# Pooling mixer: bands before the projection, channel groups, and router logits on column tiles

## The diff under test

The bands, scaled by the row norm (`scale_bands`), are multiplied with x directly: x is the stationary operand and the product comes out transposed, with channels on partitions (`pool_tokens(i, j)`, 144 columns wide so that 16 columns reach into the next block). The transposed copy of x, the broadcast `ffn_norm` and the separate band blocks for the previous tokens are no longer loaded; x is loaded first, over two queues. The projection, the sum, the transposes and the squares go by groups of 256 channels over all tokens. The logits are made with the router as a 32-column stationary operand on four column tiles, over 256 tokens at a time, copied to SBUF and summed by four small products. The normed rows are written by ScalarE with the row's scale alone, after the last norm is known; `ffn_norm` is applied where `x_in` is written. PE's overflow block is a loop on the chip and no longer unrolled.

```diff
 # sync: loads
-            load_pool_w(0); load_xT(0); load_pool_w(1); load_xT(1); load_xT(2)
-            bands; load_xT(3); ffnb
+            for i in (0, 2):
+                sp.dma_start(h[:, i, :], x[i * P:(i + 1) * P, :]).then_inc(x_loaded[i], 16)
+            sp.dma_start(ring[:, BAND, 0:2 * BAND_WIDTH], bands).then_inc(bands_loaded, 16)
+            ... pool_w in two halves
                 elif s == WP:
-                    sp.wait_ge(z_psum, NT)
+                    sp.wait_ge(mix_done, 2 * len(WINDOWS))
                 elif s == BAND:
-                    sp.wait_ge(mix_done, NT)
-                elif s == XT:
                     sp.wait_ge(logits_done, 1)
                 elif s == ROWS:
                     sp.wait_ge(rows_stored, 16 * NT)
 # scalar
+            scale_bands(2); scale_bands(3)
+            for j in range(0, ND, CPG):
+                copy_pooled(j)
+            copy_hT(0)
+            square_h(0, 0, 2)
+            copy_hT(2)
+            square_h(1, 2, 3)
+            copy_hT(4)
+            square_h(2, 3, 4)
+            square_root(3, 1, slice(0, NT))
+            copy_hT(6)
+            actv.wait_ge(logits_T_psum, 1)
+            actv.activation(logits_T[:, 0:T // 2], bank[0][:, 0:T // 2], ACT.Copy).then_inc(logits_T_ready[0], 1)
+            actv.wait_ge(rstd_ready, 3)
+            for i in range(NT):
+                actv.activation(rows[:, i, :], h[:, i, :], ACT.Copy, scale=rstd[:, 1, i:i + 1]).then_inc(r_ready, 1)
...
-                actv.activation(x_in[:, e % 2, 0:4, 0:places(e)], bank_of_rows(2, e), ACT.Copy).then_inc(x_in_ready[0], 1)
+                for j in range(4):
+                    ins = actv.activation(x_in[:, e % 2, j, 0:places(e)], bank_of_rows(2, e)[:, j, :], ACT.Copy,
+                                          scale=ffnn[:, j:j + 1])
+                ins.then_inc(x_in_ready[0], 1)
 # vector: bands 0 and 1 scaled, then pool_w scaled, then
+            for j in range(1, ND, CPG):
+                copy_pooled(j)
+            add_mixed(0)
+            add_mixed(1)
+            copy_hT(1)
+            add_mixed(2)
+            copy_hT(3)
+            add_mixed(3)
+            copy_hT(5)
+            copy_hT(7)
+            chain(rsqrt_mean(3, 1, slice(0, NT)))
-            norm_rows(0) ... norm_rows(3)
 # tensor
+            def pool_tokens(i, j):
+                n = P + REACH if i + 1 < NT else P
+                return pe.matmul(bank[j][:, i * P:i * P + n], h[:, i, j * P:(j + 1) * P],
+                                 scaled[:, i, j // CPG, 0:n], start=(i == 0), stop=(i == NT - 1),
+                                 skip_group_check=True)
+            def project(g):
+                pe.wait_ge(wp_ready, CPG * (g + 1))
+                for c in range(CPG):
+                    pe.wait_ge(pooled_ready[c], g + 1)
+                for i in range(NT):
+                    for c in range(CPG):
+                        j = CPG * g + c
+                        last = pe.matmul(bank[2 * g + i // 2][:, (i % 2) * GC:(i % 2 + 1) * GC],
+                                         pooled[:, j, i * P:(i + 1) * P], wp[:, j, :],
+                                         start=(c == 0), stop=(c == CPG - 1))
+...
+            def logits(a):
+                for c in range(CPG):
+                    pe.wait_ge(hT_ready[c], 2 * a + 2)
+                for b in range(2):
+                    for q in range(4):
+                        j = 4 * a + q
+                        last = pe.matmul(bank[b][q * ROUTER:(q + 1) * ROUTER, 0:T // 2], wr[:, j, :],
+                                         hT[:, j, b * (T // 2):(b + 1) * (T // 2)], start=(a == 0), stop=(a == 1))
+            # order: pool_tokens of blocks 0, 1, then of 2, 3; project 0, 1; transpose 0; project 2;
+            # transpose 1; project 3; transpose 2; logits(0); transpose 3; logits(1)
+            for b in range(2):
+                pe.wait_ge(logits_T_ready[b], 1)
+                for i in (2 * b, 2 * b + 1):
+                    last = pe.matmul(bank[6][:, i * NR:(i + 1) * NR], logits_T[:, i * P:(i + 1) * P],
+                                     cst[:, STACK:STACK + NR], start=True, stop=True)
+            last.then_inc(logits_done, 1)
...
-                for j in range(OV):
+                with pe.Fori(0, OV) as j:
```

More of the change, by code:

```diff
@@ L1 @@
+import itertools
 from contextlib import ExitStack
@@ L21 @@
 FAR_ROW = 2048
-BAND_NOW, BAND_PREV, BAND_FIRST, BANDS = 0, 4, 8, 12
+REACH = 16
+BAND_FIRST, BAND_NOW = 0, 1
+BAND_WIDTH = len(WINDOWS) * (P + REACH)
+ROUTER = 32
 IDENT, BEFORE, ONES, SLOT, HALF_SLOT = 0, 1, 2, 3, 4
@@ L27 @@
 DESC, TILE_NO, PAIR, TOKEN, UPPER = VEC, VEC + 16, VEC + 32, VEC + 40, VEC + 48
-CONSTS = VEC + 49
+STACK = VEC + 49
+CONSTS = STACK + ROUTER
 UNITS = 18
@@ L48, in shape_constants @@
 def shape_constants(E, T):
-    bands = np.zeros((P, BANDS, P), np.float32)
+    bands = np.zeros((P, 2, len(WINDOWS), P + REACH), np.float32)
     s, t = np.arange(P)[:, None], np.arange(P)[None, :]
@@ L56, in shape_constants @@
         now = ((s <= t) & (s > t - w)).astype(np.float32)
-        bands[:, BAND_NOW + g] = now / np.float32(w) - eye
-        bands[:, BAND_PREV + g] = (s - P > t - w) / np.float32(w)
-        bands[:, BAND_FIRST + g] = now / np.minimum(t + 1, w).astype(np.float32) - eye
+        bands[:, BAND_NOW, g, 0:P] = now / np.float32(w) - eye
+        bands[:, BAND_FIRST, g, 0:P] = now / np.minimum(t + 1, w).astype(np.float32) - eye
+        bands[:, :, g, P:] = ((s - P > t - w) / np.float32(w))[:, None, 0:REACH]
     c = np.zeros((P, CONSTS), np.float32)
@@ L74, in shape_constants @@
             c[:, TOKEN + k * (T // P) + i] = i * P + np.arange(P) - FAR_ROW
-    return bands.reshape(P, BANDS * P), c
+    return bands.reshape(P, 2 * BAND_WIDTH), c
 def unit_of(E, e, m, a):
@@ L86, in units_in_order, with build @@
     return sorted(every, key=lambda x: unit_of(E, *x))
-def build(nc, x, x_t, router, pool_w, pool_scale, ffn_norm, w_gate, w_up, w_down, final_norm, bands, consts,
+def build(nc, x, vectors, router, pool_w, pool_scale, w_gate, w_up, w_down, final_norm, bands, consts,
           out, G):
@@ L176, in build @@
         expert_no = sb("expert_no", [P, 16], I32)
-        WP, PSCALE, BAND, Z, XT, ROWS = 9, 10, 11, 12, 14, 16
+        ovalue_now = mask[:, 0:NT, 0:2]
+        WP, PSCALE, BAND, SCALED, XT, ROWS = 9, 10, 11, 12, 14, 16
         wp = ring[:, WP, :].rearrange("p (j d) -> p j d", j=ND)
         pscale = ring[:, PSCALE, 0:D]
[L182 to L185, removed]
+        band = ring[:, BAND, 0:2 * BAND_WIDTH].rearrange("p (n w) -> p n w", n=2)
+        wr = ring[:, BAND, 2 * BAND_WIDTH:2 * BAND_WIDTH + ND * ROUTER].rearrange("p (j n) -> p j n", j=ND)
+        logits_T = ring[:, BAND, 2 * BAND_WIDTH + ND * ROUTER:2 * BAND_WIDTH + ND * ROUTER + T]
+        scaled = ring[:, SCALED:SCALED + 2, :].rearrange("p u w -> p (u w)")[:, 0:NT * BAND_WIDTH]\
+            .rearrange("p (i g t) -> p i g t", i=NT, g=len(WINDOWS))
+        pooled = ring[:, XT:XT + 2, :].rearrange("p u w -> p (u w)").rearrange("p (j t) -> p j t", j=ND)
+        hT = pooled
         rows = ring[:, ROWS:ROWS + 2, :].rearrange("p u w -> p (u w)").rearrange("p (i d) -> p i d", i=NT)
-        ffnb = yrow[:, 0, :]
         PART, FNORM, PLAN = 6, 10, 11
@@ L203, in build @@
         x_loaded = [sem(f"x_loaded{i}") for i in range(NT)]
-        xT_loaded = [sem(f"xT_loaded{i}") for i in range(NT)]
         bands_loaded = sem("bands_loaded")
         pscale_loaded = sem("pscale_loaded")
-        ffnb_loaded = sem("ffnb_loaded")
+        wr_loaded = sem("wr_loaded")
         consts_loaded = sem("consts_loaded")
@@ L220, in build @@
         count_by_ready = sem("count_by_ready")
-        z_psum = sem("z_psum")
-        z_ready = sem("z_ready")
+        scaled_ready = [sem(f"scaled_ready{i}") for i in range(NT)]
+        pooled_psum = sem("pooled_psum")
+        pooled_ready = [sem(f"pooled_ready{c}") for c in range(2)]
         mix_done = sem("mix_done")
@@ L225, in build @@
         hT_psum = sem("hT_psum")
-        hT_ready = sem("hT_ready")
+        hT_ready = [sem(f"hT_ready{c}") for c in range(2)]
+        logits_T_psum = sem("logits_T_psum")
+        logits_T_ready = [sem(f"logits_T_ready{b}") for b in range(2)]
         r_ready = sem("r_ready")
@@ L328, in _ @@
         def _(sp):
-            def load_pool_w(a):
+            for i in (0, 2):
+                sp.dma_start(h[:, i, :], x[i * P:(i + 1) * P, :]).then_inc(x_loaded[i], 16)
+            sp.dma_start(ring[:, BAND, 0:2 * BAND_WIDTH], bands).then_inc(bands_loaded, 16)
+            for a in range(2):
                 half = slice(a * (ND // 2), (a + 1) * (ND // 2))
@@ L397, in _ @@
         def _(pool):
-            pool.dma_start(small[:, :], router).then_inc(small_loaded, 16)
+            pool.dma_start(small[:, :], vectors).then_inc(small_loaded, 16)
             pool.memset(table_in[:, :], 0.0).then_inc(table_in_cleared, 1)
@@ L402, in _ @@
```

(168 more changed lines are left out.)

76 lines of the change are left out of this document (25 added, 51 removed).

## The program it belongs to

```python
def rmsnorm(x, g):
    return x * rsqrt(mean(x * x, axis=-1) + EPS) * g

def pool_mixer(xn, w_pool, scale):          # windows 2, 4, 8, 16; 256 channels each
    for g, w in enumerate(POOL_WINDOWS):
        outs.append((upper - lower) / count[None, :, None] - xf[..., sl])  # trailing mean minus token
    y = einsum('bsgc,gcd->bsgd', stack(outs), w_pool).reshape(B, S, D)
    return y * scale

h = x + pool_mixer(rmsnorm(x, mix_norm), pool_w, pool_scale)
hn = rmsnorm(h, ffn_norm)
# router: logits of 4 groups and 16 experts from hn; top-1 group, top-2 experts in it
# expert e: (silu(hn @ w_gate[e]) * (hn @ w_up[e])) @ w_down[e], weighted and summed per token
h = h + hier_moe(hn, ...)
out = rmsnorm(h, final_norm)
```

## Where the time went without the edit

| | |
|---|---|
| Time, median of 3 (lowest, highest) | 344.14 us (344.11, 345.37) |
| Profiled execution: its own time, its span | 345.0 us, 343.2 us |
| TensorE (PE) busy | 302.2 us (88%) |
| VectorE (DVE), ScalarE (ACT), GpSimd (POOL) busy | 88.5, 68.9, 43.9 us |
| DMA moved | 126.16 MB, mean 368 GB/s |
| From 80 to 310 us: PE busy, DMA rate | 230.00 us of 230, 389 GB/s |
| From 6 to 54 us: DMA rate | 402 to 425 GB/s |
| Chain that ended last: PE, DMA, DVE | 82%, 8%, 7% |
| PE clock granted in forty slices, in tenths | 999999556999... to 787 at the end |

### Profiler output for the unedited kernel

The page is one execution under the profiler, slowest core; times in us unless marked ns, Lnnn a source line. Parts: engine busy times, 40 slices in busy tenths (PEclk is TensorE's granted clock), DMA queues, the critical chain, the costliest instruction groups (busy, mean ns, idle before and its releaser), DMA issues.

```text
span 343.2 us, 9551 instructions
## 1 busy us (share of the span) xinstructions
PE 302.2 (88%) x4283; PEld 246.4 (72%) x4283; DVE 88.5 (26%) x242; ACT 68.9 (20%) x153; POOL 43.9 (13%) x61
## 2 busy tenths in 40 slices
PE   0499995299999999999999999999999999998480
PEld 0288995179999999999999999999864454443120
DVE  0231456870020202020202020202021011102795
ACT  1253541101121212121212121211111111101241
POOL 4000011221020202020202020202021021101043
PEclk9999995569999999999999999999999999999787
DMA  7999999898999999999999999999999999994905
GB/s 245 402 418 424 419 423 419 347 329 312 346 388 347 419 369 417 376 422 363 419 368 419 371 421 364 414 363 420 369 417 372 371 404 389 422 388 170 407 14 238
DMA packets 21709, 126.16 MB, mean 368 GB/s; under 512 B 3099, under 2 KB 4139, under 8 KB 8864
## 3 DMA queue, kind: packets, MB, share of 16 engines
q1 hardware_dynamic: 17040, 111.94, 82.6%
q0 software_dynamic: 3904, 10.94, 9.1%
q10 hardware_dynamic: 720, 2.62, 2.2%
HBM read 118.42 MB, written 9.70 MB: 373 GB/s over the span
## 4 chain that ended last, share of the span: by engine, by line
PE 82%; DMA 8%; DVE 7%; issue 1%; ACT 1%; SPq 0%; POOL 0%; POOLq 0%; DVEq 0%; ACTq 0%
PE bank L1060 29%; PE bank L1057 18%; PE bank L1051 17%; DMA ring<-in_pool_w 4%; PE bank L951 4%; PE bank L1037 4%; PE bank L984 3%; DMA ring<-expert_parts 2%; PE bank L1045 2%; PE bank L966 2%; PE bank L967 2%; DVE h L909 1%; DVE h L917 1%; DVE h L922 1%; PE bank L976 1%; PE bank L1022 1%
## 5 line engine op out<-in xcount | busy, mean ns | idle before, releaser
L1060 PE MATMUL bank<-ring,x_in 128*32 128x128 f32 x960 | 110.0, 275 | 0.0
L1057 PE MATMUL bank<-ring,x_in 128*32 128x384 f32 x960 | 108.8, 492 | 0.0
L1060 PEld LDWEIGHTS bank<-ring,x_in 128*32 128x32 f32 x960 | 104.0, 111 | 0.3
L822 DVE COPY yrow<-bank 32x128 f32<-32x128 f32 (+2 forms) x46 | 18.5, 402 | 141.9 <-PE bank L1060 103.0
L1060 PE MATMUL bank<-ring,act_in 128*32 128x128 f32 x480 | 54.0, 273 | 0.0
L1057 PE MATMUL bank<-ring,act_in 128*32 128x384 f32 x480 | 53.4, 486 | 0.0
L1060 PEld LDWEIGHTS bank<-ring,act_in 128*32 128x32 f32 x480 | 52.4, 110 | 0.0
L1051 PE MATMUL bank<-ring,x_in 128*32 128x256 f32 x768 | 44.2, 380 | 0.0
L1057 PEld LDWEIGHTS bank<-ring,x_in 128*32 128x32 f32 x960 | 37.7, 111 | 3.1 <-issue 1.7
L1051 PEld LDWEIGHTS bank<-ring,x_in 128*32 128x32 f32 x768 | 24.4, 110 | 15.7 <-issue 1.6
L569 ACT ACTIVATE yrow<-bank 32x128 f32<-32x128 f32 (+2 forms) x46 | 16.6, 360 | 66.7 <-PE bank L1060 47.3
(11 more groups left out here) (132 smaller groups left out, 219.7 us busy)
## 6 DMA issues: line engine op xcount, KB each, us to landing
ring<-in_w_gate SPq DMA_DIRECT2D x32, 1024.0 KB, 10.0
ring<-in_w_up SPq DMA_DIRECT2D x32, 1024.0 KB, 11.2
ring<-in_w_down SPq DMA_DIRECT2D x32, 1024.0 KB, 11.6
ring<-expert_parts SPq DMA_DIRECT2D x4, 1024.0 KB, 9.4
h<-in_x ACTq DMA_DIRECT2D x4, 512.0 KB, 11.9
ring<-in_x_t SPq DMA_DIRECT2D x4, 512.0 KB, 15.8
normed_rows<-ring POOLq DMA_DIRECT2D x4, 512.0 KB, 10.0
out<-h SPq DMA_DIRECT2D x4, 512.0 KB, 2.6
```

The costliest lines, as they stand in the source:

```text
L822: ins = v.tensor_copy(yrow[rows_, e % 2, cols], src)
L1057: pe.matmul(dst[j * TILE:(j + 1) * TILE, 0:THREE], of_tile(j), w[:, 0:THREE], start=start, stop=stop)
L1060: last = pe.matmul(dst[CAP:P, j * QUARTER:(j + 1) * QUARTER], of_tile(j), w[:, THREE:HALF], start=start and j == 0, stop=stop, skip_group_ ...
```

## A guess before measuring

TensorE was taken to bound the kernel up to the first gathered rows and stay busy to 310 us. Transposes moving from 71.3 to about 62.5 us gave 344.1 - 8.5 = 335.6 us; predicted 335.5 us, range 330.5 to 341.

## On the chip

Change in run time: +1.9%.

| | before | after |
|---|---|---|
| Time, median (lowest, highest) | 344.34 us (344.11, 345.37) | 351.01 us (350.65, 351.48) |
| Ratio after to before, 95% interval | | 1.0189 (1.0163 to 1.0214) |
| Profiled execution: its own time, its span | 345.0, 343.2 us | 350.65, 348.8 us |
| Routing starts (logits scaled by VectorE) | 56.02 us | 47.16 us |
| First slot numbers written | 65.11 us | 56.33 us |

What follows compares the result with a forecast made beforehand.

Steps and rivals of the forecast that it cites:

- TensorE's work shrinks, and the routing starts near 43 us: Mixer before routing: some 28 us of TensorE work in place of 39, plus waits; routing 13 us earlier.
- The row stores land 10.0 us after issue, the gather is issued near 57 us: Before the experts: ScalarE writes rows until about 46 us; a 10.0 us landing puts the gather after the slot numbers (52 us).
- The transposes start about 5 us after the gather is issued: First expert's gathered rows: transposes start near 62 us, with the gather issued near 57 us.
- Four ScalarE copies cost 0.5 us once: Copies into x_in: four ScalarE copies in place of one cost 0.5 us more.
- An earlier start carries through to the end: Expert stage: TensorE is busy in every microsecond to 310 us, so an earlier start should reach the end; 8.5 us taken off.
- a weight stream that holds back part of the gain: Expert stage: the weight stream, running at full rate, may hold back part of the gain; no size or chance of its own.
- The rival that I named for a slower outcome: Mixer: waits halve TensorE's clock, projections go from 14 to 28 us, stores land later, time near 348 us; slower 0.07.

## Review

### Why the prediction was wrong

The prediction was 335.5 us (330.5 to 341), faster by 8.5 us; the kernel took 351.01 us, 6.7 us more than before. The main cause is a collision on the DMA queues that the change created. The router's last product now frees ring units 11 to 15 all at once, so 5 MB of weights are issued between 47.15 and 49.8 us, together with the four 0.5 MB stores of normed rows (46.5 to 49.6 us). In the kernel before, three of these units went out near 47 us and two at 56.02 us, the stores in two pairs from 43.7 to 53.8 us, and they landed after 8.0 to 11.2 us. Now the last store lands after 16.1 us, and the first gather, whose slot numbers are there at 56.33 us, is issued at 66.64 us. The end of the stores also frees units 16 and 17, whose 2 MB go out beside the gather, which then lands after 8.84 us. Holding back only the first five units until the stores had landed brought the stores to 3.0 to 4.0 us and the time to 340.99 us; holding back only the last two until the gather had landed brought the transposes 5.2 us forward and the time to 345.44 us. With both collisions removed the first transposes started at 61.65 us in place of 75.53 us, 9.5 us sooner than in the kernel before.

Step by step:

- **TensorE's work shrinks, and the routing starts near 43 us.** The direction was right and the size too large: it started at 47.16 us, 8.9 us sooner and not 13. The bands landed only at 12.3 us, so the first product came at 12.9 us, not 11; the 32 band products took 10.3 us and not 7.7, because I had scaled a 144-column product down from a 256-column one. These two, 4.5 us together, are more than the whole miss of 4.2 us. From the first projection at 23.19 us to 47.16 us it took 24.0 us, slightly less than the 24.4 to 25.4 us that my terms give (projections 13.9, transposes 3.5, logits 3, waits 4 to 5). Inside it the projections cost 13.8 us, as said; the logits were under-sized, at 2.1 us and 1.9 us more for the four products that sum them, and the waits over-sized, at 2.5 us of idle TensorE.
- **The row stores land 10.0 us after issue, the gather is issued near 57 us.** This is the step that failed. The 10.0 us was a reading of the kernel before, under its own neighbours; I carried it over as if it belonged to the store. The same store took 3.0 to 4.0 us with free queues and up to 16.1 us beside 5 MB. ScalarE's rows were late too: the last store was issued at 49.6 us and not near 46. So the gather came 9.6 us after its forecast, about 3.6 us for the later rows and 6.1 us for the longer landing. With the first five units held back the gather was issued at 57.40 us, close to the forecast 57, but by luck: the rows were as late, the landing was far under 10.0 us, and the gather waited for the slot numbers (56.25 us).
- **The transposes start about 5 us after the gather is issued.** This failed as well: the gather took 8.84 us. In the kernel before, no weights were issued beside it: the next went out 2.45 us later, because their unit waited for the choice of experts, and the weight queue moved nothing from 68 to 70 us. After the change the same landing of the stores releases both the gather and the weights.
- **Four ScalarE copies cost 0.5 us once.** Right: with the single copy put back, and the factor `ffn_norm` left out, 0.54 us less. The sum that used it was loose by 0.3 us: from 71.3 to 62.5 us is 8.8 us, and 8.5 us were taken off.
- **An earlier start carries through to the end.** Right for starts between 66.6 and 75.5 us: in the kernel before, in the changed one and in three variants of it, the stretch from the ninth gate product to the results of the last visit but one is 231.88 or 231.89 us. It fails beyond: with units 11 to 17 held back until the first gather had landed, the experts started at 61.65 us, but TensorE waited for weights, the stretch became 234.00 us, the scatter behind it took 6.54 us where it took 2.65 us with only the first five units held back, and the time was 342.71 us. The prediction had named this rival, a weight stream that holds back part of the gain, but without a price. The equality also leaves no room in the later visits for the factor applied in x_in; TensorE's overflow block as a loop was not tried alone.
- **The clock.** Not in the sum. TensorE was granted half its clock (0.50 in the stretches, 1.2 GHz of 2.4) from about 45 us to about 82.5 us, having had only short products and a long wait; in the kernel before it was down from about 51.5 to about 75.4 us. Eight steps of the first gate took 5.78 us in place of 4.66.

Against the kernel before, 4.37 us (transposes later), 0.56 us (copies) and 1.12 us (clock) make 6.05 us, and the results of the last visit but one are 6.04 us late. The rival that I named for a slower outcome, projections at half the clock, did not occur: the granted clock was 1.00 through all of them.

### What to carry to other kernels

A landing time read in a profile belongs to what was in the queues at that moment, not to the transfer. When a change moves the instant at which buffers come free, list which bulk loads that instant releases and which small latency-bound transfers are issued within the same few microseconds; here one wait more on the bulk loads turned a 1.9% loss into a 1.0% gain. But holding bulk loads back idles the DMA engines: the variant that held back all seven units started its experts 4.9 us sooner still and ended no sooner.

### What the runs showed of the hardware

While the stores (q0, issued by GpSimd) and the weights (q1, issued by SyncE) overlap in the changed kernel, they get equal numbers of packets and not of bytes. From 56 to 62 us its DMA view (queue, packets, MB, share) has:

```profile
q1 hardware_dynamic: 236, 1.67, 66.1%
q0 software_dynamic: 237, 0.84, 34.5%
```

From 54 to 62 us it is 304 to 305. The weight packets are twice as large (7.1 against 3.5 KB), so the stores get a third of the 421 GB/s, 140 GB/s. By my estimate the 1.57 MB of stores left at 50 us need 11 us at that rate; the last one landed 15.7 us later, and from 50 to 52 us the store queue moved no packet, for which I have no cause. The first gather does not fit so simply: from 69 to 72 us its queue had 26 packets and the weights' 156, so the equal share is shown for the stores alone. The Trainium skill, in "DMA: Bandwidth & Descriptors", section "Queues, rings and completion order", says that each DMA engine takes turns between the queue rows that have work, one whole packet at a time; by that rule, and if the packets of both queues hold equally many of the pieces that the profile counts, the counts should be equal while both have work, and the trace agrees from 54 to 62 us.

A float32 product with a full 128-column stationary operand and 144 moving columns (128 in the last of the four blocks) took 0.32 us here at full clock (10.27 us for 32), while those with 20 and with 256 columns took 0.21 and 0.43 us. Scaling by columns alone gives 0.24 us for it and is too low; a straight line through the other two gives 0.33 us.
